# A new opening for a two-layer block: x loaded turned, vectors loaded as columns, modulation pieces taken in runs

## What was changed

x is laid out on the host with features on partitions and loaded in four parts ahead of all pieces; the vectors are laid out as columns on the host and loaded in one transfer. The squares are taken by ScalarE from the turned x, summed over features by 32 matmuls with a column of ones, and 1/rms is spread over all partitions by two matmuls. The turning matmuls, their copies and the row loads are gone. A scale run now takes four strips in a row, after all pieces that hold them have landed. No chunk is held back beyond its slot. VectorE multiplies x by gain and 1/rms and then forms the low part in one operation, where it had applied gain and shift and subtracted. Every engine's order in the opening is written out.

```diff
-                if j == 0:
-                    pool.wait_ge(shift_used, FIRST_CHUNK)
+                if j in CHUNK_BEHIND:          # CHUNK_BEHIND = {}
...
+            def load_turned_x():
+                for q in range(4):
+                    sp.dma_start(x_turned[:, 4 * q:4 * q + 4, :].rearrange("p k t -> p (k t)"),
+                                 d["x_turned"][:, 4 * q * T:4 * (q + 1) * T]).then_inc(x_turned_landed[q], 16)
+            load_turned_x()
-            for n, (block, p) in enumerate(PIECE_OF):
+            for block, p in PIECE_OF:
                 opening_piece(block, p, 1)
                 opening_piece(block, p, 0)
-                if n == 0:
-                    load_x()
...
-            def turn_vectors(tiles):
-            def turn_x(half):
...
-            def scale_piece(block, p):
-                n = FIRST_PIECE[block] + p
+            def scale_run(block, run):
                 w, rows = WIDTH[block], PIECE_ROWS[block]
-                tile, slot, arrived = opening_slot(n, 1)
-                pe.wait_ge(arrived, 16 * (n // 4 + 1))
+                together = STRIPS // rows
+                first = run * together
...
+                for p in range(first, first + together):
+                    n = FIRST_PIECE[block] + p
+                    pe.wait_ge(opening_slot(n, 1)[2], 16 * (n // 4 + 1))
-                for k in range(rows):
+                for strip in range(STRIPS):
...
-                mm.then_inc(scale_used, 1)
+                mm.then_inc(scale_used, together)
...
+            def sum_squares():
+                for q in range(4):
+                    pe.wait_ge(xt_squared, q + 1)
+                    for k in range(4 * q, 4 * q + 4):
+                        for half in range(2):
+                            mm = pe.matmul(ps[:, 3, half:half + 1], x_squares[:, k, half * P:(half + 1) * P],
+                                           ones[:, 0:1], start=k == 0 and half == 0, stop=k == DT - 1,
+                                           skip_group_check=True)
+                mm.then_inc(xt_summed, 1)
+            def spread_root():
+                pe.wait_ge(xt_inverse, 1)
+                for half in range(2):
+                    mm = pe.matmul(ps[:, 2, half * P:(half + 1) * P], x_root[:, half:half + 1].to_broadcast([P, P]),
+                                   ident, start=half == 0, stop=half == 1, skip_group_check=True)
+                mm.then_inc(xt_spread, 1)
...
             def start():           # TensorE
+                pe.wait_ge(const_set, 3)
+                sum_squares()
+                pe.wait_ge(consts_landed, 16)
+                pe.wait_ge(c_silu, 1)
+                scale_run(0, 0)
+                spread_root()
+                scale_run(0, 1)
+                scale_run(0, 2)
+                scale_run(0, 3)
                 block_columns(0)
+                scale_run(1, 0)
+                scale_run(1, 1)
+                scale_run(1, 2)
+                opening_chunks(0, 1)
+                scale_run(1, 3)
+                block_columns(1)
...
+                opening_chunks(14, 15)
+                block_columns(3)
+                keep_warm(6, 4)
+                scale_run(4, 0)
+                scale_run(4, 1)
+                opening_chunks(15, 17)
+                scale_run(4, 2)
+                opening_chunks(17, 18)
+                scale_run(4, 3)
+                opening_chunks(18, 19)
+                block_columns(4)
+                opening_chunks(19, 24)
...
             def start():           # VectorE, its end
+                shift_piece(4, 2)
+                shift_piece(4, 3)
+                opening_remainders(19, 21)
+                take_block(4)
+                scale_block(4)
+                opening_remainders(21, 22)
+                low_block(4)
+                opening_remainders(22, 24)
...
-            def apply_block(block):
+            def scale_block(block):
+                dve.wait_ge(xt_kept, 1)
+                for k in range(2 * FIRST_PAIR[block], 2 * (FIRST_PAIR[block] + PAIRS[block])):
+                    dve.scalar_tensor_tensor(x_turned[:, k, :], x_turned[:, k, :], gains[:, k:k + 1], rstd[:, :],
+                                             ALU.mult, ALU.mult).then_inc(xt_scaled, 1)
+            def low_block(block):
+                for k in range(2 * FIRST_PAIR[block], 2 * (FIRST_PAIR[block] + PAIRS[block])):
+                    dve.wait_ge(xt_scaled, k + 1)
+                    dve.wait_ge(opening_hi, k + 1)
+                    dve.scalar_tensor_tensor(acts[:, k, 1, :], x_turned[:, k, :], mods[:, k:k + 1],
+                                             acts[:, k, 0, :].bitcast(F32), ALU.add,
+                                             ALU.subtract).then_inc(opening_lo, 1)
```

More of the change, by code:

```diff
@@ L78 @@
 N_COLUMNS = _at
-V_TILES = -(-N_COLUMNS // P)
 C_IDENT, C_RT, C_WIN, C_FREQ, C_HEAD = 0, 128, 256, 320, 321
@@ L124 @@
 LATENT_ROUNDED = {2: 1, 0: 3, 4: 3, 1: 5, 5: 5, 3: 6}
[L125 to L133, removed]
+CHUNK_BEHIND = {}
 class Packed:
@@ L661, in build @@
         row_3_landed, row_4_landed = sem("row_3_landed"), sem("row_4_landed")
-        t_1 = Turn(x_tok, gains, (mods, 0), x_turned, 1)
+        opening_hi, opening_lo = map(sem, ("opening_hi", "opening_lo"))
         att1 = Attention(v1_tok, prob1, prob1_t, att_out, MLA_SCALE, lag=3, paired=True)
@@ L699, in build @@
         dve_chain = sem("dve_chain")
-        loads = sem("loads")
-        const_set, cols_turned, cols_moved, x_parked = map(
-            sem, ("const_set", "cols_turned", "cols_moved", "x_parked"))
+        const_set, cols_landed, consts_landed, masks_landed = map(
+            sem, ("const_set", "cols_landed", "consts_landed", "masks_landed"))
+        x_turned_landed = [sem(f"x_turned_landed{q}") for q in range(4)]
+        xt_squared, xt_summed, xt_root, xt_inverse, xt_spread, xt_kept, xt_scaled = map(
+            sem, ("xt_squared", "xt_summed", "xt_root", "xt_inverse", "xt_spread", "xt_kept", "xt_scaled"))
         x_loads = sem("x_loads")
-        late_loads = sem("late_loads")
         c_sig, c_silu = map(sem, ("c_sig", "c_silu"))
@@ L810, in _ @@
         def _(pool):
[L811 to L815, removed]
+            pool.dma_start(masks_i[:, :], d["masks"]).then_inc(masks_landed, 16)
             ph = phases[0]
@@ L1093, in keep_warm @@
                               skip_group_check=True)
-            def scale_piece(block, p):
-                n = FIRST_PIECE[block] + p
+            def scale_run(block, run):
                 w, rows = WIDTH[block], PIECE_ROWS[block]
-                tile, slot, arrived = opening_slot(n, 1)
-                pe.wait_ge(arrived, 16 * (n // 4 + 1))
-                if p == 0 and block:
+                together = STRIPS // rows
+                first = run * together
+                if run == 0 and block:
                     pe.wait_ge(row_out, block)
-                for k in range(rows):
-                    turn, strip = divmod(rows * p + k, STRIPS)
-                    c = DT + rows * p + k
+                for p in range(first, first + together):
+                    n = FIRST_PIECE[block] + p
+                    pe.wait_ge(opening_slot(n, 1)[2], 16 * (n // 4 + 1))
+                for strip in range(STRIPS):
+                    tile, slot, _ = opening_slot(FIRST_PIECE[block] + first + strip // rows, 1)
+                    k = strip % rows
+                    c = DT + rows * first + strip
                     mm = pe.matmul(ps[strip * STRIP:(strip + 1) * STRIP, 6, 0:w],
                                    silu_c[:, c:c + 1].to_broadcast([P, STRIP]),
-                                   tile[:, slot, k * w:(k + 1) * w], start=turn == 0,
-                                   stop=turn == DT // STRIPS - 1, skip_group_check=True)
-                mm.then_inc(scale_used, 1)
+                                   tile[:, slot, k * w:(k + 1) * w], start=run == 0,
+                                   stop=run == DT // STRIPS - 1, skip_group_check=True)
+                mm.then_inc(scale_used, together)
             def block_columns(block):
@@ new lines, in spread_root, with opening_chunks @@
+            def spread_root():
[4 more added lines that the diff above has]
+                mm.then_inc(xt_spread, 1)
+            def opening_chunks(first, end):
+                for j in range(first, end):
+                    pe.wait_ge(opening_lo, phases[0].chunks[j][1] + 2)
+                    token_chunk(phases[0], j)
@@ L1166, in start @@
-                keep_warm(7, 4)
-                block_columns(0)
[L1168 to L1181, removed]
@@ new lines, in start @@
+                scale_run(1, 3)
+                block_columns(1)
+                opening_chunks(1, 2)
+                scale_run(2, 0)
+                opening_chunks(2, 3)
+                scale_run(2, 1)
+                opening_chunks(3, 4)
+                scale_run(2, 2)
+                opening_chunks(4, 5)
```

(210 more changed lines are left out.)

62 lines of the change are left out of this document (9 added, 53 removed).

## The program it belongs to

```python
cond = jax.nn.silu(c)                                   # 1 x 2048
mod = cond @ w_mod[layer] + b_mod[layer]                # 2048 x 12288, float32
shift_a, scale_a, gate_a, shift_m, scale_m, gate_m = [m[:, None, :] for m in jnp.split(mod, 6, axis=-1)]
h = _rmsnorm(x, pre_mix_g[layer]) * (1.0 + scale_a) + shift_a
proj = h @ w_in[layer]                                  # first q_lat (512), kv_lat + k_rope (320), part of hi (512)
```

## Where the time went without the edit

| | before |
|---|---|
| time, median of three | 2631.21 us |
| span of the profiled execution | 2628.2 us |
| PE busy | 2564.4 us (98%) |
| VectorE busy | 1857.3 us (71%) |
| ScalarE busy | 1200.9 us (46%) |
| chain that ended last | PE 75%, DVE 3% of the span |
| moved by DMA, mean | 567.09 MB, 216 GB/s |

### Its profile

One profiled execution on the slowest core, in us unless ns is written; L12 is line 12 of the kernel. 1 busy time (PEld: TensorE's weight loads), 2 busy tenths in 40 slices (PEclk: granted clock), 3 DMA queues, 4 the chain that ended last, 5 costly groups with the idle time before them and its releaser, 6 DMA issues.

```text
span 2628.2 us, 39796 instructions
## 1 busy us (share of the span) xinstructions
PE 2564.4 (98%) x15037; PEld 2160.5 (82%) x15037; DVE 1857.3 (71%) x2312; ACT 1200.9 (46%) x1538; POOL 55.8 (2%) x83
## 2 busy tenths in 40 slices
PE   6999999989999999999999999999999999999998
PEld 4678877778888888888888888888888888888887
DVE  6778899888864466645659999896666666665444
ACT  4354644564434344444544444475544444444443
POOL 2100000020000000000010000000000000000000
PEclk9999999999999999999999999999999999999999
DMA  9988875858866666666565655566466656666664
GB/s 381 365 297 303 280 289 182 310 196 288 283 214 199 194 186 187 193 194 192 174 202 176 206 163 169 169 200 202 157 201 186 187 187 185 190 192 208 193 193 158
DMA packets 156187, 567.09 MB, mean 216 GB/s; under 512 B 17965, under 2 KB 18386, under 8 KB 155168
## 3 DMA queue, kind: packets, MB, share of 16 engines
q1 hardware_dynamic: 150912, 548.47, 63.7%
q0 software_dynamic: 4832, 16.68, 1.8%
q10 hardware_dynamic: 320, 0.25, 0.0%
HBM read 563.22 MB, written 2.11 MB: 215 GB/s over the span
## 4 chain that ended last, share of the span: by engine, by line
PE 75%; DVE 3%; issue 1%; ACT 1%; POOL 0%; DVEq 0%; ACTq 0%; POOLq 0%
PE ps L889 31%; PE ps L886 15%; PE ps L908 9%; PE ps L909 9%; PE ps L910 9%; DVE w_lo L1905 1%; DVE pr L1996 0%; PE ps L991 0%; PE ps L1017 0%; PE ps L945 0%; DVE tmp L2028 0%; DVE pr L2036 0%; PE ps L1009 0%; POOL ring L834 0%; ACT w_hi L1393 0%
## 5 line engine op out<-in xcount | busy, mean ns | idle before, releaser
L1905 DVE TENSOR_TENSOR w_lo<-w_raw,w_hi 128x1024 fp32r<-128x1024 f32 x868 | 1049.7, 1217 | 627.6 <-ACT w_hi L1390 348.0
L889 PE MATMUL ps<-acts,w_hi 128*128 128x512 f32 x4096 | 1322.8, 398 | 16.5 <-DVE w_lo L1905 7.4
L886 PEld LDWEIGHTS ps<-acts,w_lo 128*128 128x128 f32 x4096 | 770.7, 188 | 167.1 <-issue 0.5
L1393 ACT CAST w_hi<-w_raw 128x1024 fp32r<-128x1024 f32 (+1 forms) x538 | 560.5, 1047 | 618.3 <-PE ps L889 513.7
L886 PE MATMUL ps<-acts,w_lo 128*128 128x256 f32 x4096 | 829.3, 279 | 1.2 <-issue 1.2
L889 PEld LDWEIGHTS ps<-acts,w_hi 128*128 128x128 f32 x4096 | 642.2, 189 | 42.1 <-issue 18.3
L1390 ACT CAST w_hi<-w_raw 128x1024 fp32r<-128x1024 f32 x330 | 341.4, 1040 | 468.3 <-PE ps L910 388.2
L908 PE MATMUL ps<-w_hi,ff 128*128 128x512 f32 x864 | 336.4, 389 | 0.0
L910 PE MATMUL ps<-w_hi,ff 128*128 128x512 f32 x864 | 336.1, 389 | 0.0
L909 PE MATMUL ps<-w_lo,ff 128*128 128x512 f32 x864 | 336.1, 389 | 0.0
L908 PEld LDWEIGHTS ps<-w_hi,ff 128*128 128x128 f32 x864 | 162.2, 188 | 34.6 <-issue 0.8
(11 more groups left out here) (336 smaller groups left out, 1537.9 us busy)
## 6 DMA issues: line engine op xcount, KB each, us to landing
w_raw<-in_down SPq DMA_DIRECT2D x216, 512.0 KB, 4.3
w_raw<-in_gate_up SPq DMA_DIRECT2D x176, 512.0 KB, 4.2
mod_w<-in_w_mod SPq DMA_DIRECT2D x128, 512.0 KB, 6.0
w_raw<-in_up SPq DMA_DIRECT2D x128, 512.0 KB, 4.4
w_raw<-in_in_cg SPq DMA_DIRECT2D x96, 512.0 KB, 4.2
w_raw<-in_out SPq DMA_DIRECT2D x64, 512.0 KB, 4.4
w_raw<-in_in_qfb SPq DMA_DIRECT2D x48, 512.0 KB, 5.7
mod_w<-in_w_mod_first SPq DMA_DIRECT2D x32, 512.0 KB, 8.8
```

The source lines that it names most:

```text
L886: mm = pe.matmul(ps[:, bank, 0:T], w_lo[:, slot, k, c:c + P], lin_.act[:, kk, 0, :], start=False, stop=at_last and n == 0, skip_group_chec ...
L889: mm = pe.matmul(ps[:, bank, :], w_hi[:, slot, k, c:c + P], lin_.act[:, kk, :, :], start=at_first, stop=at_last and n == 1, skip_group_che ...
L1393: act.copy(w_hi[:, slot, 0:kn, 0:lin_.width], w_raw[:, slot, 0:kn, 0:lin_.width]).then_inc(hi_ready, 1)
L1905: dve.tensor_tensor(low[cut], raw[cut], high[cut].bitcast(F32), ALU.subtract).then_inc(lo_ready, 1)
```

## A guess before measuring

DMA alone was to bound the opening: last shift piece at 116 us, plus 2.1, 6.5 and 7.3 us, ends it at about 132 instead of 137.6; the TensorE-bound rest shifts 5.5 us earlier, giving 2625.5 us, range 2620 to 2631.

## On the chip

The edit hardly moved the run time (+0.26%).

| | before | after |
|---|---|---|
| time, median of six | 2630.53 us | 2638.86 us |
| range | 2628.85 to 2633.06 us | 2636.34 to 2641.21 us |
| ratio, 95% interval | | 1.0026 [1.0016, 1.0036] |
| span of the profiled execution | 2628.2 us | 2638.1 us |
| PE busy | 2564.4 us | 2569.2 us |

The kernel became slower by 0.26%, 6.8 us by the ratio (4.2 to 9.5 us). The forecast was 2625.5 us.

A forecast was written before the change was run, and what follows sets the result against it.

The forecast's parts named there:

- The saving on TensorE: In the opening: 10.0 us of turning matmuls, 2.5 us of diagonal wait and an estimated 6 us of scale matmuls go.
- the sums of squares: Work added on TensorE in the opening, mostly while x arrives and the engine stood idle; no time was set.
- slots held by runs: Slower case: runs hold slots until both pieces are used, DMA pauses, clock falls; 2634 us; slower by over 0.2%: 0.12.
- the DMA alone sets the pace: Opening: TensorE's pile of chunks is gone by the end; last shift piece about 116 us, end about 132 instead of 137.6.
- The sum behind it: Opening's end, after the 2.1 us accumulation: 6.5 us for columns, remainders, gains and split, then 7.3 us for three chunks.
- The four strips in a run: Scale matmuls in the opening: two strips in a piece take about as long as four in a run; saves 6 us.
- The rest of the kernel follows the opening's end: After the opening the kernel is bound by TensorE and should shift by as much as the opening, 5.5 us earlier.

## Review

### Why the prediction was wrong

**The main cause.** The kernel became 6.8 us slower (ratio 1.0026, 1.0016 to 1.0036) because the end of the opening hangs on the last modulation pieces of the second-last block of columns, and these came 3 us later. VectorE used the last shift piece of that block at 108.61 instead of 105.66 us, and the first chunk of that block started at 117.09 instead of 113.29 us. By 105 us 30.68 MB had moved on the queue of x and the pieces, against 32.04 before: of the missing 1.36 MB, 0.83 were not moved at all, and 0.53 were one weight chunk that went out ahead of the pieces. With three chunk transfers held behind these pieces, and the first scale runs between the sums so that slots come free earlier, 32.16 MB had moved, the piece was used at 105.63 us, and the time was 1.0003 (0.9993 to 1.0014) of the kernel before. The same kernel without the hold took 1.0026 (1.0016 to 1.0037). The hold alone, on the changed kernel, gave 1.0008 (0.9998 to 1.0019). The hold takes more chunks out of the way than the change had put in, 17 by 105 us where it had been 18 before and 19 after; so these runs show that the end hangs on those pieces, and not how the lateness divides between the bytes that were not moved and the early chunk.

**The saving on TensorE: right that it is lost, wrong in its size.** The prediction said that the 10.0 us of turning matmuls would go, that the sums of squares would fit into TensorE's idle time while x arrives, and that most of the saving would be lost in waiting for pieces. The last is what happened: 15.6 us of waits for pieces in the first 180 us (9.4 and 6.2), against 8.8 before. But the sums, for which the prediction set nothing, were mis-sized. x arrives by 14.9 us, and the sums ran from 10.9 to 24.7 us, 215 ns from one instruction to the next: 13.8 us, of which 9.8 came behind the arrival of x. That was at the lower level of TensorE's clock. At the 112 ns that column matmuls of the same shape take at a granted clock of 1.00, the 64 would take an estimated 7.2 us.

**The sums are not free for the DMA either.** They stand ahead of the first scale run, so no scale slot comes free before 25.7 us; SyncE waited 15.5 us, and the DMA ran dry between 24 and 28 us. The prediction named slots held by runs as the way to a slower kernel, at 2634 us. The DMA ran dry from held slots only once, behind the sums; in the middle of the opening it stayed full. Closing that dry stretch alone gave 1.0026 again. On top of the held chunks it brought the pieces' bytes by 105 us from 31.46 to 32.16 MB, while the times, 1.0008 and 1.0003, do not differ clearly.

**The failed step: "the DMA alone sets the pace, it moves the same bytes, so the last shift piece lands at about 116 us and the opening ends at 132".** The last pieces were in at 119.2 us, as before (119.1 us), and VectorE took them only from 123.8 us on; their accumulation, which the prediction started at 116 us, began at about 125.9. The sum behind it held: from the end of the accumulation to the end of the last chunk, 127.99 to 141.35 us, is 13.4 us against the forecast 13.8. Two things are wrong in the step.
- The same bytes in another order are not the same. One chunk more than before had gone out by 105 us, 8.79 MB against 8.26, and it could not be multiplied before the pieces behind it had come. It was not the missing hold of the first chunk that sent it out: the new order of VectorE forms the remainder of an earlier chunk, which frees the slot, ahead of the last shift pieces, and so the transfer started at 97.86 instead of 102.20 us. The Trainium skill's page "DMA: Bandwidth & Descriptors", section "Queues, rings and completion order", says that each DMA engine takes turns between the queues that have work for it. The trace agrees: this chunk, on GpSimd's queue, was through by 105 us while pieces on SyncE's queue were waited for, and holding three chunks (1.37 MB) moved the use of the last piece from 108.61 to 104.87 us:

```profile
104.87 1.54 DVE L2527 SCALAR_TENSOR_TENSOR mod_acc<-mod_more,silu_c,mod_acc 128x512 f32<-128x512 f32 x2 [1.00 <-DMA mod_more<-in_w_mod_first]
```

- The last piece of all is not what ends the opening. Behind the second-last block VectorE has a fixed list: that block's gains and low parts, four pieces of the last block, and the remainders of the chunks between them. It ran through it from 113.2 to 129.9 us almost without a pause, and before the change from 109.5 to 126.8 us. So a delay of the second-last block goes on to the end, and when the last block's pieces land does not matter, as long as they land before their turn.

**From the piece to the total.** The last of the 24 chunks started 3.75 us later (138.60 against 134.85 us). The next phase lost 1.7 us more: its weights use the same slots, freed by VectorE, and TensorE came to turn the latent vectors at 156.70 instead of 151.23 us, 5.5 us late. Before, then after:

```profile
151.23 1.03 PE L1195 MATMUL ps<-consts,q_tok 128*128 128x128 f32 x8
156.70 1.04 PE L1200 MATMUL ps<-consts,q_tok 128*128 128x128 f32 x8
```

This place goes with the time in seven of the eight changed kernels: with the hold of the first chunk put back it was 12.5 us late and the time 14.5 us longer by the ratio, in the changed kernel 5.5 and 6.8, with three chunks held 3.3 and 2.1, with the interleaved sums as well 2.0 and 0.8. The one apart is the kernel with the interleaved sums alone, whose profiled execution, 11.4 us late, was one of its longest.

In the profiled execution of the changed kernel another 3.9 us went between there and 456 us, in a stretch from 420 to 440 us where the granted clock was 0.83, against 1.00 before. Of the nine kernels profiled, seven, the one before among them, spent 303 to 305 us between the two places, and two, the changed one and the one with three chunks held alone, 308.8 and 309.6 us. Six with the changed opening are thus without it, so it is not counted as an effect of the change. That the interval of the ratio reaches from 4.2 to 9.5 us leaves room for it.

**What was right.** The four strips in a run are cheaper, 12.2 and 10.8 us in place of 12.5 and 16.1, a saving of 5.6 us where the prediction had estimated 6. The rest of the kernel follows the opening's end, so nothing is given back later.

**What stays open.** The start, where 0.46 MB were lost from 4 to 6 us while ScalarE's queue loaded the columns, constants and positions, was not tried by itself. Nor was the lower clock level up to about 50 us: the kernel with hold and interleaved sums reached the time before the change without an edit to it. With hold and interleaved sums the last chunk started at 134.98 us, as before, but the latent vectors were still turned 2.0 us later than before the change (153.22 us); what the next phase loses there is not explained, and the time does not resolve it.

### What to carry to other kernels

When the DMA is full, a prefetch that lands before it can be used can push back what is waited for, so hold it behind the loads that the next step needs; and look at what frees its slot, for a new order on one engine can send it out earlier. Bytes that a dry or slow stretch leaves unmoved are missing later as well; here they were the larger share of what was missing. Find the load on which the end hangs by going back from the last instruction, not by taking the last load: here the list of one engine behind the second-last block set the end. Work moved into an engine's idle time is free only if nothing behind it in that engine's order frees slots.

### What the runs showed of the hardware

- Matmuls with a 128x128 float32 tile as weights and a single moving column ran 112 ns from one instruction to the next at a granted clock of 1.00 (0.95 us for eight, 0.50 for four), and 215 ns at the lower level (64 in 13.78 us; eight in 1.87 us where the granted clock was 0.53). The Trainium skill's page "TensorE: Matmul & The Clock Gate", section "LDWEIGHTS (loading the stationary operand)", gives a time in ns of columns divided by 1.2; for 128 columns that is an estimate of 107 ns. The trace agrees at the upper level, 112 ns, and not at the lower, where the measured 215 ns decides.
- The granted clock fell in some kernels and not in others with nearly the same work. With the columns of the second-last block taken ahead of a chunk, and the filler matmuls behind them left out, it was 0.53 from 110 to 118 us, for most of it the lower of its two levels (1.2 of 2.4 GHz), behind a wait of 3.34 us; in the changed kernel it was 1.00 there, behind a wait of 2.89 us. The two groups of column matmuls then took 1.87 and 1.84 us instead of 0.95 and 1.03. What made it fall is not shown.
